# Cross-attention reordered: head by head over both token tiles, queries normalised two heads at a time

**Profiler page.** How to read it: one execution, slowest core, us unless ns; L and a number is a source line. 1 busy time by engine, 2 the same in 40 slices (tenths; PEclk the granted TensorE clock), 3 DMA queues, 4 the chain that set the end, 5 groups by cost and what they waited for, 6 DMA issues and landing times.

```text
span 1454.7 us, 14458 instructions
## 1 busy us (share of the span) xinstructions
PE 1142.2 (79%) x5962; PEld 563.6 (39%) x5962; DVE 326.3 (22%) x843; ACT 198.2 (14%) x468; POOL 43.7 (3%) x79
## 2 busy tenths in 40 slices
PE   8999998977768766685869999998866666666575
PEld 5775455543223222231325776465312212122121
DVE  1216543132021110110102286232201101011011
ACT  2024302210000010000002252131000000000000
POOL 0110000000000000000001100000000000000000
PEclk9999999979889898997989999998988888789888
DMA  9663373369999999999998355534999999999996
GB/s 368 217 232 116 114 284 123 116 243 418 426 425 428 427 423 427 427 427 425 428 409 319 116 174 207 199 116 173 403 427 428 426 427 426 427 427 428 427 427 264
DMA packets 94356, 477.99 MB, mean 329 GB/s; under 512 B 6390, under 2 KB 15054, under 8 KB 44878
## 3 DMA queue, kind: packets, MB, share of 16 engines
q1 hardware_dynamic: 93367, 475.25, 80.7%
q10 hardware_dynamic: 919, 1.74, 0.3%
HBM read 475.92 MB, written 1.05 MB: 328 GB/s over the span
## 4 chain that ended last, share of the span: by engine, by line
PE 54%; DMA 37%; DVE 4%; SPq 1%; ACT 1%; issue 1%; POOL 0%; DVEq 0%; ACTq 0%; POOLq 0%
PE bank L1445 51%; DMA ring<-exp_w 36%; PE bank L1452 2%; SPq L563 1%; DMA conv_mem<-memT 1%; DMA ring<-w_in 1%; ACT fox_ssd L746 0%; DVE SCO L1029 0%; DVE fox_ssd L1193 0%; DVE X L1038 0%; ACT H L897 0%; DVE proj_ht L976 0%; ACT SCO L742 0%; DVE proj_ht L997 0%; DVE Y L1284 0%
## 5 line engine op out<-in xcount | busy, mean ns | idle before, releaser
L1445 PE MATMUL bank<-ring,proj_ht 128*32 128x512 f32 (+3 forms) x2496 | 455.0, 673 | 153.4 <-DMA ring<-exp_w 150.8
L1445 PEld LDWEIGHTS bank<-ring,proj_ht 128*32 128x32 f32 (+1 forms) x2496 | 170.4, 142 | 393.8 <-issue 380.9
L1445 PE MATMUL bank<-ring,SCO 128*32 128x512 f32 x928 | 128.8, 690 | 67.4 <-DMA ring<-exp_w 58.4
L1038 DVE TENSOR_TENSOR X<-X,bank 128x512 f32<-128x512 f32 x64 | 44.0, 688 | 310.0 <-PE bank L1445 310.0
L1445 PE MATMUL bank<-ring,H 128*128 128x512 f32 x256 | 112.5, 593 | 0.0
L1445 PE MATMUL bank<-proj_ht,H 128*128 128x128 f32 x512 | 77.1, 304 | 28.4 <-DVE proj_ht L997 25.9
L1445 PEld LDWEIGHTS bank<-proj_ht,H 128*128 128x128 f32 x512 | 67.5, 209 | 67.3 <-DVE proj_ht L997 36.9
L1445 PEld LDWEIGHTS bank<-ring,SCO 128*32 128x32 f32 x928 | 35.4, 124 | 145.9 <-issue 133.6
L1029 DVE SCALAR_TENSOR_TENSOR SCO<-Y,bank 128x512 f32<-128x512 f32 x16 | 17.1, 1069 | 289.6 <-PE bank L1445 289.6
L1445 PE MATMUL bank<-fox_ssd,proj_ht 128*128 128x512 f32 x128 | 59.1, 604 | 17.8 <-ACT fox_ssd L746 17.8
L1445 PEld LDWEIGHTS bank<-ring,H 128*128 128x128 f32 x256 | 47.7, 190 | 55.6 <-issue 55.0
(11 more groups left out here) (211 smaller groups left out, 819.6 us busy)
## 6 DMA issues: line engine op xcount, KB each, us to landing
ring<-exp_w SPq DMA_DIRECT2D x182, 2048.0 KB, 19.9
ring<-w_in SPq DMA_DIRECT2D x8, 2048.0 KB, 17.3
ring<-xa_wkv SPq DMA_DIRECT2D x4, 2048.0 KB, 10.0
ring<-w_out SPq DMA_DIRECT2D x4, 2048.0 KB, 9.5
ring<-xa_wq SPq DMA_DIRECT2D x4, 2048.0 KB, 9.6
ring<-xa_wo SPq DMA_DIRECT2D x4, 2048.0 KB, 7.7
ahead<-xa_wkv SPq DMA_DIRECT2D x4, 2048.0 KB, 28.1
ring<-w_in SPq DMA_DIRECT2D x6, 1024.0 KB, 12.8
```

The costliest lines, as they stand in the source:

```text
L1038: last = v.tensor_tensor(x, x, bank[B_SCAT[i]][:, :], ALU.add)
L1445: return nc.tensor.matmul(dst, lhsT, rhs, start=start, stop=stop)
```

**Timings so far.**

- time, median of 3: 1458.95 us (1457.89 to 1459.53)
- profiled execution, own time: 1456.56 us
- its span: 1454.7 us
- TensorE busy: 1142.2 us (79%)
- VectorE busy: 326.3 us (22%)
- ScalarE busy: 198.2 us (14%)
- bytes moved by DMA: 477.99 MB, mean 329 GB/s
- chain that ended last: PE 54%, DMA 37%, DVE 4%

**Reference program.**

```python
def memory_cross_attention(h, mem_n, wq, wkv, qn_g, kn_g, wo):
    q = rmsnorm((h @ wq).reshape(B, S, XA_HEADS, XA_HEAD_DIM), qn_g)
    k, v = jnp.split(mem_n @ wkv, 2, axis=-1)
    k = rmsnorm(k.reshape(B, MEM_LEN, XA_HEADS, XA_HEAD_DIM), kn_g)
    ...
    s = jnp.einsum("bshd,bmhd->bhsm", q, k) * (XA_HEAD_DIM ** -0.5)
    p = jax.nn.softmax(s, axis=-1)
    o = jnp.einsum("bhsm,bmhd->bshd", p, v).reshape(B, S, D_MODEL)
    return o @ wo
```

**Patch.** TensorE and VectorE get lists for the cross-attention. The order is by heads with both tiles in turn. `q 1 1` stands behind the first three scores, and both `out2` products of tile 0 stand behind all heads. Queries are normalised per (two heads, tile), with a semaphore for each, and a score waits only for the transposes of its own two heads. Each of the 8 pairs has its own buffer of softmax weights and its own columns of maxima and sums. The output of a head is made for both tiles at once, with 256 moving columns and into a whole bank, and copied out by one instruction. An `out2` product waits head by head for its inputs.

```diff
+CROSS_PE = [("qT", 0, 0), ("xs", 0, 0), ("xs", 0, 1), ("qT", 0, 1), ("xs", 0, 2), ("q", 1, 1), ("qT", 1, 0),
+            ("xs", 1, 0), ("xs", 1, 1), ("xs", 0, 3), ("xpT", 0, 0), ("xpT", 1, 0), ("qT", 1, 1), ("xs", 1, 2),
+            ("xo", 0), ("xs", 1, 3), ("xpT", 0, 1), ("xpT", 1, 1), ("xo", 1), ("xpT", 0, 2), ("xpT", 1, 2), ("xo", 2),
+            ("xpT", 0, 3), ("xpT", 1, 3), ("xo", 3)]
+CROSS_DVE = [("norm", 0, 0), ("norm", 1, 0), ("qT", 0, 0), ("max", 0, 0), ("max", 0, 1), ("qT", 0, 1), ("max", 0, 2),
+             ("share", 0, 0), ("norm", 0, 1), ("share", 0, 1), ("share", 0, 2), ("qT", 1, 0), ("max", 1, 0),
+             ("max", 1, 1), ("max", 0, 3), ("share", 1, 0), ("norm", 1, 1), ("share", 1, 1), ("share", 0, 3),
+             ("qT", 1, 1), ("max", 1, 2), ("max", 1, 3), ("share", 1, 2), ("share", 1, 3)]
...
-    for step in cross_steps():
-        jobs += step
-    jobs += [("out2", 0, 1)] + two("xT", 0) + [("out2", 1, 1), ("router",)] + two("xT", 1)
+    jobs += [("out2", 0, 0), ("out2", 1, 0), ("out2", 0, 1)] + two("xT", 0) + [("out2", 1, 1), ("router",)] + two("xT", 1)
...
-        XP, XPT = view(sq, 0, 4, S), view(Yf, 0, 4, S)
+        XP = [view((sq, dqt_flat)[n // 4], n % 4 * S, S) for n in range(2 * XH)]
+        XPT = [view(Yf, n * 512, 2, NT, P) for n in range(2)]
...
+                def take_q(n, t):
+                    copy_q(n, t)
+                    act.wait_ge(*copied(l, ("q", n, t)))
+                    for h in (2 * n, 2 * n + 1):
...
+                for job in CROSS_PE:
+                    if job[0] == "q":
+                        take_q(1, 1)
+                    elif job[0] == "xs":
+                        k = cross_no(*job[1:])
+                        act.wait_ge(xmax, at(xmax, l, k + 1))
+                        nc.scalar.activation(XP[k], bk(l, job)[:, 0:S], ACT.Exp, bias=xp_max[:, k:k + 1],
+                                             scale=XD ** -0.5, accum_out=xp_sum[:, k:k + 1]).then_inc(read(l, job), 1)
+                    elif job[0] == "xpT":
+                        _, t, h = job
+                        copy_out(l, job, XPT[h % 2][:, :, t, :],
+                                 bk(l, job)[:, 0:2 * P].rearrange("p (m s) -> p m s", m=2))
+                    elif job[0] == "xo":
+                        h = job[1]
+                        copy_out(l, job, mixT[:, :, 2 * h:2 * h + 2, :].rearrange("p t c s -> p c t s"),
+                                 bk(l, job)[:, :].rearrange("p (c t s) -> p c t s", c=2, t=NT))
...
-                def transpose_q(t):
-                    pe.wait_ge(q_normed, at(q_normed, l, t + 1))
+                def transpose_q(t, i):
+                    pe.wait_ge(q_normed, at(q_normed, l, Q_NORMS.index((i, t)) + 1))
...
+                    elif job[0] == "xs":
+                        _, t, h = job
+                        pe.wait_ge(*copied(l, ("qT", t, h // 2)))
...
+                    else:
+                        h = job[1]
+                        for t in range(NT):
                             pe.wait_ge(*copied(l, ("xpT", t, h)))
+                        pe.wait_ge(*free(l, job))
+                        for i in range(2):
+                            d0 = h * XD + i * P
+                            for m in range(2):
+                                last = mm(bk(l, job)[:, i * S:(i + 1) * S], VM[:, m, d0:d0 + P],
+                                          XPT[h % 2][:, m, :, :].rearrange("p t s -> p (t s)"),
+                                          start=m == 0, stop=m == 1)
+                        last.then_inc(filled(l, job), 1)
+
+                def out2(n, t):
+
+                    job, w = ("out2", n, t), arrived(l, ("wo", n))
+                    pe.wait_ge(*free(l, job))
+                    for c in range(KC):
+                        if c % 2 == 0:
+                            pe.wait_ge(*copied(l, ("xo", c // 2)))
+                        last = mm(bk(l, job)[:, :], mixT[:, t, c, :], w[:, c, :], start=c == 0, stop=c == KC - 1)
+                    last.then_inc(filled(l, job), 1)
+
+                for n in range(2):
+                    out2(n, 0)
```

More of the change, by code:

```diff
@@ L97 @@
 AFTER_CB = [("kv", 3, 1), ("in", "z1", 1)]
-CROSS = [(t, h) for t in range(NT) for h in range(XH)]
-CROSS_LAG = 2
-N_MS = 5
[L104 to L116, removed]
+CROSS_PE = [("qT", 0, 0), ("xs", 0, 0), ("xs", 0, 1), ("qT", 0, 1), ("xs", 0, 2), ("q", 1, 1), ("qT", 1, 0),
[6 more added lines that the diff above has]
+             ("qT", 1, 1), ("max", 1, 2), ("max", 1, 3), ("share", 1, 2), ("share", 1, 3)]
+MAXIMA = [_job[1:] for _job in CROSS_DVE if _job[0] == "max"]
+SHARES = [_job[1:] for _job in CROSS_DVE if _job[0] == "share"]
+Q_NORMS = [_job[1:] for _job in CROSS_DVE if _job[0] == "norm"]
+N_MS = 5
 def list_jobs(l):
@@ L141, in list_jobs @@
     jobs += [("ysT", t) for t in range(NT)]
-    jobs += two("hT2", 0) + [("q", 0, 0)] + two("hT2", 1) + [("q", 1, 0), ("q", 0, 1)] + two("qT", 0)
-    for step in cross_steps():
-        jobs += step
-    jobs += [("out2", 0, 1)] + two("xT", 0) + [("out2", 1, 1), ("router",)] + two("xT", 1)
+    jobs += two("hT2", 0) + [("q", 0, 0)] + two("hT2", 1) + [("q", 1, 0), ("q", 0, 1)] + CROSS_PE
+    jobs += [("out2", 0, 0), ("out2", 1, 0), ("out2", 0, 1)] + two("xT", 0) + [("out2", 1, 1), ("router",)] + two("xT", 1)
     return jobs + [("rank",), ("total",)]
@@ L337, in trunk, with cross_no @@
         PT = view(Yf, 0, 2, 2 * S)
-        XP, XPT = view(sq, 0, 4, S), view(Yf, 0, 4, S)
-        xp_max, xp_sum = (b[:, :, :].rearrange("p a b -> p (a b)") for b in (smax, ssum))
+        XP = [view((sq, dqt_flat)[n // 4], n % 4 * S, S) for n in range(2 * XH)]
+        XPT = [view(Yf, n * 512, 2, NT, P) for n in range(2)]
+        xp_stat = gate_in[:, :, :].rearrange("p a b -> p (a b)")
+        xp_max, xp_sum = view(xp_stat, 0, 2 * XH), view(xp_stat, 2 * XH, 2 * XH)
+        def cross_no(t, h):
+            return MAXIMA.index((t, h))
         XG = view(proj, 0, KC, P)
@@ L397, in trunk @@
         k_ss, k_rs = sem("k_ss", 2 * NT), sem("k_rs", 2 * NT)
-        q_ss, q_rs = sem("q_ss", NT), sem("q_rs", NT)
+        q_ss, q_rs = sem("q_ss", 2 * NT), sem("q_rs", 2 * NT)
         x_ss, x_rs = sem("x_ss", 3 * NT), sem("x_rs", 3 * NT)
@@ L404, in trunk @@
         MT_ready = sem("MT_ready", 1)
-        k_normed, q_normed = sem("k_normed", 2 * NT), sem("q_normed", NT)
+        k_normed, q_normed = sem("k_normed", 2 * NT), sem("q_normed", 2 * NT)
         X_ready = sem("X_ready", 2 * NT)
@@ L575, in spare_free @@
                 elif i == 3:
-                    sp.wait_ge(*full(l, ("xo", 1, XH - 1)))
+                    sp.wait_ge(*full(l, ("xo", XH - 1)))
                 else:
@@ L684, in _ @@
                 rsqrt_x(1)
-                for t in range(NT):
-                    rsqrt(ssk[:, t, :], XD, q_ss, at(q_ss, l, t + 1), q_rs)
+                for i, (n, t) in enumerate(Q_NORMS):
+                    rsqrt(ssk[:, t, 2 * n:2 * n + 2], XD, q_ss, at(q_ss, l, i + 1), q_rs)
                 rsqrt_x(2)
@@ L899, in square_q @@
                     last.then_inc(q_ss, 1)
[L901 to L920, removed]
+                take_q(0, 0)
+                take_q(1, 0)
+                take_q(0, 1)
+                for job in CROSS_PE:
[14 more added lines that the diff above has]
+                                 bk(l, job)[:, :].rearrange("p (c t s) -> p c t s", c=2, t=NT))
                 for t in range(NT):
@@ L1310, in _ @@
                 transposed_x("hT2", g_ch[:, G_2, :], 1)
[L1312 to L1318, removed]
-                        copy4(l, ("qT", t, i), QT[:, t, 4 * i:4 * i + 4, :])
[L1321 to L1325, removed]
+                for kind, *what in CROSS_DVE:
+                    if kind == "norm":
+                        n, t = what
+                        dve.wait_ge(q_rs, at(q_rs, l, Q_NORMS.index((n, t)) + 1))
+                        times_gain([Q_tm[:, t, h * XD:(h + 1) * XD] for h in (2 * n, 2 * n + 1)],
+                                   ssk[:, t, 2 * n:2 * n + 2], "xa_qn_g").then_inc(q_normed, 1)
+                    elif kind == "qT":
+                        t, i = what
+                        copy4(l, ("qT", t, i), QT[:, t, 4 * i:4 * i + 4, :])
+                    elif kind == "max":
+                        job, k = ("xs", *what), cross_no(*what)
                         dve.wait_ge(*full(l, job))
-                        if j >= 4:
-                            dve.wait_ge(*full(l, ("xpT", *CROSS[j - 4])))
-                        m = xp_max[:, j % 4:j % 4 + 1]
+                        m = xp_max[:, k:k + 1]
                         link(v.tensor_reduce(m, bk(l, job)[:, 0:S], AX.X, ALU.max))
                         v.tensor_scalar(m, m, -XD ** -0.5, None, ALU.mult).then_inc(xmax, 1)
[L1333 to L1340, removed]
+                    else:
+                        k = cross_no(*what)
+                        dve.wait_ge(*copied(l, ("xs", *what)))
```

(39 more changed lines are left out.)

**Predicted.** The prediction took TensorE's cross-attention to set when the full-rate expert-weight DMA stream starts and ends. From a net loss of 4.5 to 6 us per layer it took 4.5: 1459 + 2 x 4.5 = 1468 us, range 1459 to 1474.

**Effect.** Change in run time: +0.6%.

The changed kernel took 1465.33 us (median of 6 runs, 1464.16 to 1468.08); the kernel before 1458.24 us (median of 6). The two medians lie 7.1 us apart; the ratio is 1.006, with a 95% interval of 1.0049 to 1.0071, which is 8.7 us (7.1 to 10.3) slower.

The account below looks back on a forecast made before the run.

Parts of the forecast that it names:

- a loss in cross-attention reaches the end one for one, twice: TensorE's gain or loss in each layer's cross-attention moves the start and end of the 427 GB/s expert-weight stream equally.
- no work became smaller: Cross-attention output jobs: one with 256 columns stands for two with 128, a pass costing about twice as much.
- weight transposes and output jobs in lockstep would wait: At the end of TensorE's list, xpT, xpT, xo alternate: 2 us wait before the second output job, 1.3 before each last two.
- the `out2` product that no longer covers the last head's chain: End of cross-attention: the first output product no longer hides the last head's chain, already included in the idle count.
- the query transposes would cost about 1 us each: Scores stand right behind the transposes feeding them, four times per layer, each about 1 us of copy latency.
- The two maxima that were to hold up the third score: The third score in cross-attention follows its copy by way of two maxima; no separate size given.
- The term that was too large: TensorE's idle time per layer in cross-attention under the new order, counted as about 9 to 10.5 us.
- the norm and the shares: Waits in cross-attention under the new order, counted at 1 us each per layer.
- The idle time before: TensorE's idle time in the old kernel's cross-attention: some 4.5 us per layer, including waits of 2.50 and 1.14.
- The strongest way to the other side: New waits overlap so only the 2.50 and 1.14 us count: 1459 - 2 x 3.6 = 1452 us; chance faster 0.13.

**Why the prediction was right.**

**The cause.** The change made the kernel 0.6% slower (about 9 us) because its new order puts jobs that depend on each other directly behind one another on TensorE, with a copy on another engine between them. Per layer TensorE waits 3.3 us for VectorE's copies of transposed queries and 3.1 us for ScalarE's copies of transposed softmax weights, against 2.50 us (for the second tile's norm) and 1.14 us (for query copies) before. With other ready jobs put into both kinds of gap, by reordering the engines' lists and nothing else, the changed kernel took 1451.2 us, 0.33% less than the kernel before.

**That a loss in cross-attention reaches the end one for one, twice: it did, but for small differences.** The stretch from the first query transpose to the third output projection grew by 4.3 and 4.6 us, together 8.9, and the run by 8.7 by the ratio of the times (7.1 between the medians). The reordered kernels bear it out: with the weight transposes moved ahead, with ready work behind the query transposes, and with both, the two stretches together were 7.6, 8.9 and 13.9 us shorter than in the changed kernel, and the runs 7.7, 9.8 and 14.1. Two smaller differences, which the prediction did not have, lie between in the profiled pair. In layer 0 the delay had shrunk to 2.9 us when the experts began (first dispatch matmul at 307.37 instead of 304.51 us), because the router's second set of matmuls ran in 1.95 us instead of 3.60, at the full clock instead of half. In layer 1 that job was 0.6 us slower than before (3.36 against 2.74). Further down, the experts began 8.9 us later in layer 1 (1018.06 against 1009.20).

**That no work became smaller: right.** An output job of 256 columns for both tiles takes 1.89 us for 8 passes, two jobs of 128 columns 1.06 each. TensorE's busy time even grew, from 46.4 to 47.0 us in layer 0 and from 47.8 to 48.7 in layer 1, which the prediction put at nothing. A score job of 4 passes, for one, shows 1.13 us right behind a wait and 1.03 without one.

**That weight transposes and output jobs in lockstep would wait: right.** The prediction had 2 us in front of the second output job and 1.3 in front of each of the last two; the trace has 1.45, 0.84 and 0.84. With the transposes moved one head ahead, all three were gone, the stretch lost 3.8 us per layer, and the kernel took 1457.65 us (0.07% above the kernel before, the interval including none). The prediction also blamed the `out2` product that no longer covers the last head's chain. In the kernel before, that product stood in front of the outputs of the last two pairs. In the run with the transposes moved ahead it stayed behind all heads, and no wait was left at the end; so the missing cover alone costs nothing, and neither does the copy of 512 columns, which stayed too.

**That the query transposes would cost about 1 us each: right, slightly too much.** They cost 0.78, 0.87, 0.79 and 0.86 us. With ready work behind each transpose they fell to 0.35 in all, and the kernel took 1455.56 us. The two maxima that were to hold up the third score added 0.1 us (0.87 against 0.78).

**The term that was too large, and why the sum still came near.** The prediction counted the idle time of the new order as 9 to 10.5 us per layer: four times about 1, 2, twice 1.3, and 1 each for the norm and the shares, which add up to 10.6. It took the lower end without giving a reason. Measured are 7.7. Each copy chain is 0.1 to 0.6 us shorter than counted, and the wait for the norm was 0.35 where 1 had been put. In front of an output job, for one, ScalarE took 0.58 us for the copy of 512 columns and 0.66 for the two of 256 together, where 0.69 and 0.37 each had been counted. The idle time before was put at 4.5 and was 4.0. So idle time grew by 3.7 us per layer, not 4.5, and the busy time that had been put at nothing grew by 0.6 and 0.9, which makes the 4.3 and 4.6 of the stretch. The mechanism was right; that 4.5 lies between these two is partly luck.

**The strongest way to the other side** was that the new waits overlap and only the removal of the waits of 2.50 and 1.14 us counts, 1452 us. The order as it stood did not do that. With its gaps filled by reordering, the changed kernel took 1451.2 us, near that figure but by another sum: the stretch's idle time fell from 4.0 to 2.4 us per layer, and layer 1 ran at the full clock. Normalising two heads at a time, put alone into the kernel before, took 1450.83 us (0.33% faster), with the wait of 2.50 us down to 0.42 in layer 0 and the wait of 1.14 still there. So the change contains a gain of about 5 us, and its order spends it and 9 more. The head-by-head order with its gaps filled is no faster than that single part (the same ratio, 0.9967), so these runs show no gain of its own from going over both tiles at once.

The Trainium skill's page "Perfetto Trace Analysis", section "Optimizing Scalar/DVE Operations", says that where ScalarE and VectorE aren't saturated but cause bubbles on other engines, breaking up their instructions may let work be completed sooner, and that grouping helps throughput where such an engine is saturated. The traces are in line with the first: in the 50.4 us of the stretch before the change VectorE is busy 13.5 us and ScalarE 15.5, and handing the norm over in halves, put alone into that kernel, cut TensorE's wait in layer 0 from 2.50 to 0.42 us. What was halved there are the hand-over and GpSimd's steps; ScalarE's and VectorE's instructions kept their size. Grouping two output copies into one of 512 columns was not tried by itself; ScalarE, which was far from saturated, was busy 15.6 us with it.

**What to carry to other kernels.**

Where engines run their lists in program order, look behind every job whose result another engine must copy: if the next job on the list reads that copy, the whole round trip is idle (here 0.8 us for one hop, 1.4 with an exponential of another job in front on the copying engine). Here ready jobs in between took nearly all of it away without any new work (3.3 to 0.35 us, and 3.1 to 0), though with both done a new wait of 0.5 us came up elsewhere. A finer grain of a producer (two heads instead of four) and a new order of consumers are separate changes; time them separately, since one may gain and the other lose. And price a stretch by what waits for it: here an idle microsecond of TensorE delays a DMA stream that afterwards holds 427 GB/s, all but the highest rate of any slice (428), so it is paid nearly in full at the end.

**What the runs showed of the hardware.**

The same instructions in the same kernel ran at different granted clocks in its two layers. In the changed kernel layer 0 of the stretch has 1.00 throughout, while layer 1 with the same waits has 4.4 us at 0.61 on average, beginning where its wait of 0.86 us ends, in which a score job that took 1.13 us in layer 0 took 1.88. The kernel before has 3.4 us at 0.59 on average in layer 1, beginning where its wait of 2.50 us ends, and its second router job in layer 0 ran at 0.50 (3.60 us) where the changed kernel's ran at 1.00 (1.95 us). The rows of that router job, first of the kernel before, then of the changed one (length, busy times, and, third from the right, the granted clock):

```profile
293.55:297.15 3.60, 3.60 (x16) 3.46 (x16) 0.00 (x0) 1.49 (x1) 0.00 (x0) 0.50 0.87 362
```
```profile
298.06:300.01 1.95, 1.95 (x16) 1.83 (x16) 0.00 (x0) 1.47 (x1) 0.00 (x0) 1.00 0.99 412
```

0.50 and 1.00 are the levels of 1.2 and 2.4 GHz. In the three runs in which the gaps around the second tile's queries were shorter (ready work put behind the query transposes, alone and with the other reordering, and the norms two heads at a time put alone into the kernel before) the stretch had 1.00 in both layers, and layer 1 gained 1.7 us more than layer 0, against the kernel that each was made from. With the weight transposes alone moved ahead, those gaps stayed, and layer 1 had 3.5 us at 0.52 on average. Each is one profiled execution, and the gaps alone don't decide it, as layer 0 shows.

The Trainium skill's page "TensorE: Matmul & The Clock Gate", Part 1, says that the clock has these two levels and is set by how busy the engine has been recently. The levels agree with the rows; by that rule shorter gaps should mean less time at half clock, and these three runs are in line with it without proving it.
